# One bank pair for scores and turned probabilities, token rows in PSUM, and a shorter lead in an encoder layer

## What was changed

- Scores and turned probabilities of a unit share `fA`; a unit has six steps instead of five, and the next unit's scores wait for the copy of the turned probabilities instead of for the exponential. Gates, output projection, norm and queries move 18 steps back, and use `fA` and `mB` in place of `fA` and `fB`.
- `fB` holds the token's row of the dots from the first slot on.
- LEAD is 24 instead of 40.
- In the first group the queries come every three steps instead of four, head 0's ids are made alone ahead of those of head 1, and dots, `w_v` gathers and scales are placed from step US0 = 196 (dots) and VS0 = 206 (scales) on, instead of from 200 and 216.

```diff
-LEAD = 40
+LEAD = 24
-A0, A_PERIOD = 0, 5
-M0, M_PERIOD = 85, 6
-O0 = 133
-L0 = 149
-K0, K_PERIOD = 161, 4
-PS0 = 162
+A0, A_PERIOD = 0, 6
+M0, M_PERIOD = 103, 6
+O0 = 151
+L0 = 167
+K0, K_PERIOD = 179, 4
-FIRST_LISTS = [spread(T0 + T_PERIOD * h, 1, 3) for h in range(PH)]
-FIRST_IDS = [spread(T0 + T_PERIOD * (2 * q + 1) + 3, 1, 4) for q in range(PAIRS)]
+K_FIRST = 3
+FIRST_LISTS = [spread(K0 + a, gap, 3) for a, gap in
+               ((8, 1), (14, 1), (25, 2), (32, 2), (43, 1), (50, 1), (59, 1), (66, 1))]
+FIRST_ALONE = spread(K0 + 11, 1, 4)
+FIRST_IDS = [spread(K0 + a, gap, 4) for a, gap in ((19, 1), (37, 1), (54, 1), (70, 1))]
+US0, VS0 = K0 + 17, K0 + 27
...
+        front_banks = (fA[:, 0:512], fA[:, 512:1024], m0, m1)
...
-                if i % PSLOTS == 0:
+                if g == 0 and i == 0:
+                    pool.wait_ge(first_handed, 1)
+                elif i % PSLOTS == 0 or g == 0 and i == TOPK:
                     pool.wait_ge(handed, g * TILES * PAIRS + i // PSLOTS + 1)
...
-            peer(-1, False)
+            for m in range(STEPS):
+                if 0 <= m - US0 < LEAD + AHEAD:
+                    gather_u(0, m - US0)
+                if m - US0 == NU - 1:
+                    for i in range(NV):
+                        gather_v(0, i)
+                if NV <= m - VS0 < LEAD:
+                    gather_v(0, m - VS0)
...
-                    if m == a + 2:
+                    if m == a + 3:
...
-                            pe.wait_ge(probs_sb, g * TILES * H + u)
+                            pe.wait_ge(probsT_sb, g * TILES * H + u)
...
-                    if m == a + 6:
+                    if m == a + 7:
                         pe.wait_ge(probs_sb, g * TILES * H + u + 1)
-                        if positive(g * TILES * H + u):
-                            pe.wait_ge(probsT_sb, g * TILES * H + u)
-                        if u == 0 and g > 0:
-                            pe.wait_ge(u_free, NU + (g - 1) * STEPS + LEAD + AHEAD)
                         for k in range(TT):
-                            last = tr(fB[:, tok(k)], probs[:, tok(k)])
+                            last = tr(fA[:, tok(k)], probs[:, tok(k)])
...
+                            if g > 0:
+                                pe.wait_ge(y_read, (g - 1) * TILES + 1)
...
-                        v.tensor_copy(probsT, fB[:, :]).then_inc(probsT_sb, 1)
+                        v.tensor_copy(probsT, fA[:, :]).then_inc(probsT_sb, 1)
...
+                    if alone:
+                        number_experts(t, 0, 1, m, FIRST_ALONE, first_handed)
...
-            def dot(g, m, i):
-                in_ps = m >= PS0 or g + 1 == GROUPS
-                h1_copied = min(g + 2, GROUPS) * TILES
-                again = m == PS0 and g + 1 < GROUPS
+            def dot(g, i):
                 g, i = slot_of(g, i)
                 t = i // SLOTS
                 dve.wait_ge(u_in[ring(g, i, NU)], landed(g, i, NU))
-                if in_ps and (i % SLOTS == 0 or again):
-                    dve.wait_ge(h1T_sb, h1_copied)
+                if i % SLOTS == 0:
+                    if g == 0:
+                        dve.wait_ge(h1T_sb, TILES)
                     dve.drain()
                     v.tensor_copy(fB[:, :], h1_peer[:, t, :])
                     dve.drain()
-                h1 = fB[:, :] if in_ps else h1_peer[:, t, :]
                 row = u_rows[:, ring(g, i, NU), :]
                 b = i // BATCH % 2
-                v.tensor_tensor_reduce(out=row, in0=row, in1=h1, scale=1.0, scalar=0.0, op0=ALU.mult,
+                v.tensor_tensor_reduce(out=row, in0=row, in1=fB[:, :], scale=1.0, scalar=0.0, op0=ALU.mult,
                                        op1=ALU.add, accum_out=dots[:, b, i % BATCH:i % BATCH + 1]).then_inc(u_free, 1)
...
-                peer(-1, m, False)
+                if 0 <= m - US0 < LEAD + AHEAD:
+                    dot(0, m - US0)
+                for k in range(LEAD // BATCH + 1):
+                    if m == VS0 + BATCH * k - 1:
+                        coefs(0, k)
```

More of the change, by code:

```diff
@@ L68 @@
 T0, T_PERIOD = K0 + 2 * K_PERIOD + 1, 2 * K_PERIOD
-FIRST_LISTS = [spread(T0 + T_PERIOD * h, 1, 3) for h in range(PH)]
-FIRST_IDS = [spread(T0 + T_PERIOD * (2 * q + 1) + 3, 1, 4) for q in range(PAIRS)]
[L71 to L75, removed]
+K_FIRST = 3
[4 more added lines that the diff above has]
+US0, VS0 = K0 + 17, K0 + 27
+T_LISTS = [spread(T0 + T_PERIOD * h, 1, 3) for h in range(2)] + [spread(a, 2, 3) for a in (204, 213, 221, 228, 239, 246)]
+T_IDS = [spread(T0 + T_PERIOD + 3, 1, 4)] + [spread(a, 2, 4) for a in (219, 240)] + [spread(252, 1, 4)]
+R_LISTS = [spread(a, 3, 3) for a in (14, 34, 52, 70, 88, 109, 125, 141)]
+R_IDS = [spread(a, 2, 4) for a in (43, 79, 118, 151)]
+for lists, ids, due in ((FIRST_LISTS, FIRST_IDS, US0 + TOPK), (T_LISTS, T_IDS, HAND0), (R_LISTS, R_IDS, HAND1)):
     for q in range(PAIRS):
@@ L80 @@
 assert all(a[0] >= T0 + T_PERIOD * h for h, a in enumerate(T_LISTS)) and R_IDS[PAIRS - 1][3] < L0
+assert all(a[0] > K0 + 2 * K_FIRST * h + K_FIRST + 4 for h, a in enumerate(FIRST_LISTS))
+assert FIRST_LISTS[0][2] < FIRST_ALONE[0] and FIRST_ALONE[3] < US0 and US0 + BATCH + 1 < VS0 and VS0 + LEAD <= STEPS
 assert LEAD % BATCH == 0
@@ L229, in layer_program @@
         gmax_done, gexp_done = sem("gmax_done"), sem("gexp_done")
-        handed, h1_handed = sem("handed"), sem("h1_handed")
+        first_handed, handed, h1_handed = sem("first_handed"), sem("handed"), sem("h1_handed")
         u_in = [sem(f"u_landed{i}") for i in range(NU)]
@@ L510, in front @@
                         last.then_inc(scores_ps, 1)
-                    if m == a + 6:
+                    if m == a + 7:
                         pe.wait_ge(probs_sb, g * TILES * H + u + 1)
-                        if positive(g * TILES * H + u):
-                            pe.wait_ge(probsT_sb, g * TILES * H + u)
-                        if u == 0 and g > 0:
-                            pe.wait_ge(u_free, NU + (g - 1) * STEPS + LEAD + AHEAD)
                         for k in range(TT):
-                            last = tr(fB[:, tok(k)], probs[:, tok(k)])
+                            last = tr(fA[:, tok(k)], probs[:, tok(k)])
                         last.then_inc(probsT_ps, 1)
-                    if m == a + 9:
+                    if m == a + 10:
                         pe.wait_ge(probsT_sb, g * TILES * H + u + 1)
@@ L528, in front @@
                         last.then_inc(pv_ps, 1)
-                    if h == H - 1 and m == a + 11:
+                    if h == H - 1 and m == a + 12:
                         pe.wait_ge(o_done, g * TILES + qt + 1)
@@ L538, in front @@
                     a = M0 + M_PERIOD * dc
-                    gb, yb = banks[dc % 2], banks[2 + dc % 2]
+                    gb, yb = front_banks[dc % 2], front_banks[2 + dc % 2]
                     for j in range(2):
@@ L572, in front @@
                             for half in range(2):
-                                last = mm(banks[2 * t + half], mT[:, k, tok(t)], w[:, half * 512:(half + 1) * 512],
+                                last = mm(front_banks[2 * t + half], mT[:, k, tok(t)], w[:, half * 512:(half + 1) * 512],
                                           start=k == 0, stop=k == KD - 1)
@@ L580, in front @@
                         for k in range(KD):
-                            last = tr((fA, fB)[t][:, tok(k)], h1_front[:, t, tok(k)])
+                            last = tr((fA, mB)[t][:, tok(k)], h1_front[:, t, tok(k)])
                         last.then_inc(h1T_ps, 1)
                 for qc in range(2 * PH):
-                    a = K0 + K_PERIOD * qc
+                    a = K0 + (K_PERIOD if g > 0 else K_FIRST) * qc
                     if m == a:
@@ L588, in front @@
                             pe.wait_ge(h1T_sb, (g + 1) * TILES)
-                            pe.wait_ge(oT_sb, (g + 1) * TILES)
-                            if g > 0:
-                                pe.wait_ge(y_read, (g - 1) * TILES + 1)
                         if positive(g * 2 * PH + qc - 1):
@@ L645, in _ @@
             for m in range(STEPS):
-                if has_slot(-1, m + LEAD, False):
-                    peer(-1, m + LEAD)
                 front(0, m)
+                if 0 <= m - VS0 < LEAD:
+                    peer(0, m - VS0)
                 dft(m)
@@ L796, in front @@
                         dve.drain()
-                    if m == a + 3:
+                    if m == a + 4:
                         dve.wait_ge(scores_ps, g * TILES * H + u + 1)
@@ L802, in front @@
                                         ALU.mult).then_inc(row_max, 1)
-                    if m == a + 7:
+                    if m == a + 8:
                         dve.wait_ge(probsT_ps, g * TILES * H + u + 1)
@@ L806, in front @@
                             dve.wait_ge(pv_ps, g * TILES * H + u)
-                        v.tensor_copy(probsT, fB[:, :]).then_inc(probsT_sb, 1)
-                    if h == H - 1 and m == a + 10:
```

(75 more changed lines are left out.)

## The computation

```python
h = layer_norm(x)
p = h @ w_in + b_in                       # latents | rotary key | Fourier channels | gates
y_a = mla_branch(...)                     # softmax(q k / sqrt(96)) v, 8 heads
y_f = real(fft2(z)) @ w_fourier
h = layer_norm(ALPHA * h + (g0 * y_a + g1 * y_f) @ w_out + b_out)

def peer(x):
    q = (x @ w_q).reshape(T, 8, 2, 128)
    sv, si = top_k(q . keys, 16)                       # per half
    cand = sv[..., 0, :, None] + sv[..., 1, None, :]
    cv, ci = top_k(cand, 16)
    expert = si0[ci // 16] * 128 + si1[ci % 16]        # 128 ids a token
    gate = softmax(cv)
    a = gelu(x . w_u[expert]) * gate
    return sum(a * w_v[expert])
h = layer_norm(ALPHA * h + peer(h))
```

## Baseline

| | before |
|---|---|
| time, median of 3 | 3741.91 us (3724.14 to 3745.63) |
| profiled execution: its time, span | 3745.86 us, 3744.1 us |
| granted TensorE clock, mean | 0.827 |
| TensorE matmul busy | 2605.2 us (70%) |
| VectorE busy | 2224.2 us (59%) |
| GpSimd busy | 2177.2 us (58%) |
| ScalarE busy | 1618.1 us (43%) |
| DMA, mean; the gathers' queue | 327 GB/s; 75.9% of 16 engines' span |

### One profiled run, no edit

The page is one execution under the profiler, slowest core; times in us unless marked ns, Lnnn a source line. Parts: engine busy times, 40 slices in busy tenths (PEclk is TensorE's granted clock), DMA queues, the critical chain, the costliest instruction groups (busy, mean ns, idle before and its releaser), DMA issues.

```text
span 3744.1 us, 40740 instructions
## 1 busy us (share of the span) xinstructions
PE 2605.2 (70%) x13952; PEld 2127.9 (57%) x13952; DVE 2224.2 (59%) x5039; ACT 1618.1 (43%) x1844; POOL 2177.2 (58%) x2075
## 2 busy tenths in 40 slices
PE   6998975677887675777886665778876754544454
PEld 3456754465775664566765664667756644444444
DVE  4234067576656657677656666776566575555542
ACT  1122013454555444555544454555554444434444
POOL 3000016677677556677776566677775566666664
PEclk9999987787898887878998887888988876666677
DMA  4202449999999999999999999999999999999997
GB/s 173 94 29 82 151 148 345 341 356 339 386 409 409 374 361 353 352 353 360 408 409 393 375 364 344 356 352 396 409 409 377 353 352 350 334 349 348 344 357 293
DMA packets 341857, 1225.08 MB, mean 327 GB/s; under 512 B 37841, under 2 KB 45522, under 8 KB 341138
## 3 DMA queue, kind: packets, MB, share of 16 engines
q0 software_dynamic: 294912, 1073.87, 75.9%
q1 hardware_dynamic: 34226, 118.98, 8.5%
q10 hardware_dynamic: 12512, 29.63, 2.1%
HBM read 1206.61 MB, written 15.73 MB: 326 GB/s over the span
## 4 chain that ended last, share of the span: by engine, by line
PE 34%; another core or an unknown queue 18%; ACT 13%; issue 10%; POOL 8%; DMA 8%; DVE 6%; DVEq 2%; ACTq 0%; SPq 0%
PE acc L631 15%; ACT av L1142 9%; POOL rows L329 4%; DMA rows<-in_peer_v,ids_peer 4%; POOL rows L338 4%; PE mB L596 4%; DMA rows<-in_peer_u,ids_peer 3%; PE fA L550 2%; PE fA L508 2%; DVE rows L918 2%; PE mB L526 1%; PE mB L390 1%; PE fB L360 1%; ACT L1133 1%
## 5 line engine op out<-in xcount | busy, mean ns | idle before, releaser
L631 PE MATMUL acc<-ident,av 128*128 128x128 f32 x8192 | 1315.0, 320 | 1011.7 <-ACT av L1142 655.5
L631 PEld LDWEIGHTS acc<-ident,av 128*128 128x128 f32 x8192 | 1138.4, 167 | 1200.9 <-ACT av L1142 743.4
L1142 ACT ACTIVATE av<-rows,coef 128x1024 f32<-128x1024 f32 x1024 | 1157.5, 1145 | 1379.9 <-remote 684.8
L329 POOL DMA_INDIRECT rows<-in_peer_u,ids_peer x1024 | 1067.9, 1043 | 734.4 <-DVE ids_peer L889 326.2
L338 POOL DMA_INDIRECT rows<-in_peer_v,ids_peer x1024 | 1061.1, 1036 | 662.0 <-ACT av L1142 378.4
L918 DVE CUSTOM_DVE_ANT_0 rows<-rows,fB 128x1024 f32<-128x1024 f32 x538 | 648.3, 1216 | 388.1 <-DMA rows<-in_peer_u,ids_peer 330.4
L918 DVE CUSTOM_DVE_ANT_0 rows<-rows,hh 128x1024 f32<-128x1024 f32 x486 | 586.5, 1222 | 214.7 <-DMA rows<-in_peer_u,ids_peer 200.1
L596 PE MATMUL mB<-hT_g,wring 128*128 128x256 f32 x1024 | 253.9, 405 | 1.1 <-ACT hT_g L1104 1.1
L550 PE MATMUL fA<-hT_g,wring 128*128 128x256 f32 x1024 | 240.4, 390 | 0.1
L596 PEld LDWEIGHTS mB<-hT_g,wring 128*128 128x128 f32 x1024 | 208.3, 209 | 30.9 <-ACT hT_g L1104 1.5
L550 PEld LDWEIGHTS fA<-hT_g,wring 128*128 128x128 f32 x1024 | 198.4, 198 | 26.9 <-issue 0.3
(11 more groups left out here) (170 smaller groups left out, 2169.7 us busy)
## 6 DMA issues: line engine op xcount, KB each, us to landing
wring<-in_wstream SPq DMA_DIRECT2D x192, 512.0 KB
rows<-in_peer_u,ids_peer POOLq DMA_INDIRECT x1024
rows<-in_peer_v,ids_peer POOLq DMA_INDIRECT x1024
hT_g<-in_x SPq DMA_DIRECT2D x8, 512.0 KB, 3.6
hres_spill<-KT ACTq DMA_DIRECT2D x8, 512.0 KB, 2.6
hT_spill<-rows ACTq DMA_DIRECT2D x1, 4096.0 KB
wring<-in_wstream SPq DMA_DIRECT2D x16, 256.0 KB
hh<-hres_spill ACTq DMA_DIRECT2D x4, 1024.0 KB
```

Of the source, the lines that this page charges most:

```text
L329: pool.indirect_dma_start(u_rows[:, ring(g, i, NU), :], None, peer_u, bass.IndirectOffsetOnAxis(ap=ids_peer[:, t, s:s + 1], axis=0)).then_ ...
L631: last = mm(acc[:, tok(k)], av[:, i % NAV, tok(k)], ident[:, :], is_transpose=True, start=i % SLOTS == 0 and k % 4 == 0, stop=i % SLOTS == ...
L1142: s.activation(av[:, i % NAV, :], v_rows[:, ring(g, i, NV), :], ACT.Copy, scale=coef[:, b, i % BATCH:i % BATCH + 1]).then_inc(scaled, 1)
```

## Expected

Gathers were taken to bound the kernel, all 2,048 staying at an unchanged pace. Starting them earlier gains about 26 us, the first group's serial attention loses 22: net 4 us gained, predicted 3736 us, range 3690 to 3780.

## Measured

Slower: a run takes 2.4% more time than it did.

The changed kernel takes 3826.19 us (median of ten runs, 3819.59 to 3834.17) against 3737.26 us (3724.14 to 3751.42) for the kernel before, run beside it: ratio 1.0236, 95% interval 1.0216 to 1.0255, so 89 us slower.

What follows compares the result with a forecast made beforehand.

Steps and rivals of the forecast that it cites:

- Time is the start of the flow plus a fixed pace: Whole kernel: time is roughly when the gather flow starts plus 2,048 gathers at 1.57 us each; the body can hardly go faster.
- the later groups have room: Step order of the groups after the first: six steps last 18 us, a unit's chain 8, so the chain fits.
- The serial chain: First group's attention: one bank pair makes a unit serial, near 8 us; estimated loss 1.4 us a unit, 22 us.
- The earlier ids and dots: Start of the gathers: head 0's ids alone save some 18 us, dots following at once 8 to 10; about 26 us.
- The strongest way to the other side: Slower case, 3785 us: full chain cost, early dots giving little, new wait draining gathers; slower by over 1% given 0.18.
- the full chain: Slower case, first group's attention: the serial chain costs the full 2.4 us a unit, 38 us.
- early dots that give little: Slower case, start of the gathers: VectorE's lists hold the early dots, which give back little; no separate size.
- the new wait ahead of the gates: Slower case: waiting for the finished rows ahead of the gates drains the gathers once a group; no separate size.

## Looking back

### Why the prediction was wrong

The prediction was 3736 us, no change (its sum, 4 us off 3741.91, gives 3738); the kernel became 89 us slower, ratio 1.0236 (1.0216 to 1.0255). The main cause of the outcome is that the flow of gathers, which bounds this kernel, starts late and then stops once: by the 81st gather the trace is 49 us behind. The largest single piece is the first group's attention, beside which no gathers run: putting it back alone, with every later group as changed, brought the ratio to 1.0115 (1.0081 to 1.0148), about 45 us. Added up, the first queries came 47 us later, earlier ids and dots gave back 20, the stop cost 21, and some 40 are left for the later groups, which makes 88. The prediction had 22 for the first, 26 for the second and nothing for the other two.

- **Time is the start of the flow plus a fixed pace.** As a frame this held for the larger part of the loss. The claim in it that the later groups have room, since six steps last 18 us and a unit's chain 8, did not. With the attention put back and LEAD at 32 the kernel started its 129th gather 17 us sooner than the kernel before and still ended at 1.0062 (1.0037 to 1.0088), so some 40 us, by estimate, are lost in the later groups. One place is found. The finish of the previous group's first tile lies beside the attention's last unit and the first gates, as it did before (the finish in step 90 before, 106 now; the gates' first product with the attention's result in step 89, now 107); new is that the gates use `mB`, through which that finish turns its sums. With the finish taken out of the way (no turn, no wait of TensorE for it, 8 steps later) the ratio fell to 1.0020 (1.0003 to 1.0038), 16 us. Which of the three gave them is not shown.
- **The serial chain costs 1.4 us a unit, 22 us.** This is the step that failed most: the chain was right, and the clock was left out of its price. The granted TensorE clock, 0.89 to 1.00 from 255 to 360 us of the kernel before, fell to 0.50 in the last 60 us of this attention; units there took 10.1 us against 5.6, and the first queries came 47 us later. 224 useless small turns in that stretch, with the serial order kept, held the clock at 1.00 from 285 us on: a unit then takes 7.2 us, 1.6 more than before and close to the forecast, and the queries come 35 us sooner. So 35 of the 47 us go with the clock and 12 to 15 with the serial order. The whole kernel went from 1.0236 to 1.0187 (1.0159 to 1.0215), 18 us; where the rest of the 35 went is not shown. The durations in the prediction's sum had been taken from rows at a higher clock, and the question of what the clock would do in a chain with more waits was not asked. What the trace shows as the clock falls is a second idle time of TensorE in each unit: in the one at 340 us, 1.04 us ahead of the turns, until the exponential is done, as before (1.05 us), and now 1.32 us ahead of the scores too, until the copy is done. The Trainium skill, "TensorE: Matmul & The Clock Gate", Part 1, says that the throttled state is the default and that activity releases it; the run with the useless turns agrees (0.50 to 1.00).
- **The earlier ids and dots gain 26 us.** From first query to first gather 25.3 us are needed instead of 35.1: 9.8 gained, where 18 had been estimated. The first 64 gathers then take 105.6 us instead of 115.4, 9.8 more, as forecast. Together 20 us, and 21 were lost again at once.
- **Not in the sum at all: the hole.** LEAD + 16 is the number of dots that the first group's front may run, LEAD that of the `w_v` rows. With 24 that is 64 rows instead of 96, and with the twelve row buffers to fill 76 gathers could go out. The 76th started at 684.5 us, while VectorE still had the lists and ids of the last heads ahead of the next dot in its program, and the gathers paused for 23.8 us; with LEAD 32 the pause came behind the 92nd and lasted 10.9 us. The 65th to the 81st took 44.8 us instead of 23.4. LEAD 32 beside the restored attention gained 20 us (1.0115 to 1.0062); LEAD 32 alone gained nothing that can be told from noise (1.0221, 1.0199 to 1.0242), which is not explained.

The strongest way to the other side had been named as the full chain, early dots that give little, and the new wait ahead of the gates, with 3785 us. It came nearer than the forecast, but not by its parts: the chain cost more than its 38 us (47), the dots did give 20 of the 26, and the wait ahead of the gates was tried only together with the turn and the place of the finish (16 us).

What stays open: with the attention put back, LEAD 32 and the finish out of the way the 65th gather goes out 34 us sooner than in the kernel before (607.1 against 640.8 us), yet the time is 0.2% above it, so some 30 to 40 us are still lost later. Of these 11 are lost by the 129th gather (717.4 against 740.5 us), where LEAD 32 still leaves a pause of 11.0 us; a LEAD of 40 with these edits was not run. A part may be that the queries' weights now flow until step 243: steps 224 to 240 took 159.4 us over three groups instead of 148.0, but steps 176 to 192 took 147.1 instead of 154.7. The change also moved the top-16 lists and ids of the later groups, by up to 18 steps, and no run tests that, the six-step units or the shared bank pair there apart.

### What to carry to other kernels

Where one stream bounds a kernel, price separately when it starts, how much of it the program admits before something else must finish, and what it meets later; a shorter lead is a smaller allowance in a prologue too. Durations from a profile hold for the clock of their stretch: a change that puts waits into a chain of small matmuls can lower the granted clock, here from 0.89 and more to 0.50, and so lengthen every matmul in it. When work is moved by some steps, list what else sits at its new place: the bank's other users and each engine's next wait.

### What the runs showed of the hardware

The busy share did not tell the slow stretch: at a clock of 0.50 TensorE was busy 13.68 of 15 us, more than the 12.89 of the run with the attention put back at 1.00. The same four matmuls of a unit's scores take 3.78 us at 0.50 and 1.88 us in the kernel before. Adding 224 matmuls made the program half a per cent faster.

GpSimd's gather instructions became shorter, 949 and 945 ns in the changed kernel against 1043 and 1036 before, where 486 of 1,024 dots read both operands from SBUF:

```profile
L329 POOL DMA_INDIRECT rows<-in_peer_u,ids_peer x1024 | 1067.9, 1043 | 734.4 <-DVE ids_peer L889 326.2
```

```profile
L337 POOL DMA_INDIRECT rows<-in_peer_u,ids_peer x1024 | 971.7, 949 | 835.8 <-DVE ids_peer L920 367.5
```

The Trainium skill, "GPSIMD Engine Reference", section Specifications, says that GpSimd's SBUF interfaces are shared with VectorE, with contention for VectorE instructions that have two SBUF inputs; these rows fit that. The kernel before shows it within one trace: the 641 gather instructions that ran beside a dot with both operands in SBUF took 1.24 us on average, the 694 beside a dot that read the token's row from PSUM 0.94 us, and the 712 beside no dot 0.95 us. No gain in time came of it here: from 1000 to 1400 us of the kernel before GpSimd was busy 269 of 400 us while the DMA share was 1.00, and the changed kernel is slower.
